# Sparse-attention decoder step: index scores of two query tiles on ScalarE and GpSimd instead of VectorE

### What is the reference?

```python
s = jnp.einsum('bqhe,bse->bqhs', qi, idx_keys)            # 8 index heads
score = jnp.einsum('bqhs,bqh->bqs', jax.nn.relu(s), wi) * IDX_SCALE
score = jnp.where(admissible[None], score, NEG)
_, idx = lax.top_k(score, topk)
```

### What does the change do?

For query tiles t = 2 and 3 ScalarE writes each head's ReLU to a buffer of its own (RS2 in the place of later query tiles, RS3 in the place of two key pages' slots). ScalarE then multiplies them with the query weights ("weigh"), tile 2 ahead of the ReLU of the sample scores, tile 3 behind the eviction of the sample scores DS and ahead of the next unit's high part. GpSimd adds the eight weighted products, seven additions a tile, each waiting for the one before, and all of them ahead of its clearing of QB and of its first low part. VectorE keeps tile 1, scales a tile's scores only before its first round, and runs 14 rounds ahead of the sample digits in place of 10. The key pages n = 6 and n = 7, which GpSimd loaded early, come later: n = 3 and 6 by GpSimd, three pages behind each low part, and n = 7 by ScalarE in units 9 and 10.

```diff
--- before.py
+++ after.py
@@ -60,7 +60,7 @@
 PLACES = 15
 
 
-KV_SPLIT = ((8, 8), (8, 8), (0, 0), (0, 8), (8, 8), (8, 8), (0, 8), (0, 8),
+KV_SPLIT = ((8, 8), (8, 8), (0, 0), (0, 8), (8, 8), (8, 8), (0, 8), (0, 0),
             (4, 6), (4, 6), (4, 6), (4, 6), (8, 8), (4, 6), (4, 6), (4, 6))
 V_HALF, V_LATE = (8, 10), (9, 11, 13, 14, 15)
 DIGITS, STEPS = 8, 3
@@ -329,6 +329,8 @@
         SQB = place("SQB", [P, TOK], at=rw + TOK)
         WQ = place("WQ", [P, 2, KT, P], F32R, at=0)
         WK = place("WK", [P, 2, KT, P], F32R, at=kw)
+        RS2 = place("RS2", [P, IDXH, 3 * P], at=8 * TOK)
+        RS3 = place("RS3", [P, IDXH, 4 * P], at=xw + 16640 + 4096)
         WBT = place("WBT", [P, NH, 512], F32R, at=xw + 16640)
         RNH = place("RNH", [P, 8, 4, P], F32R, at=xw + 16640)
         RNL = place("RNL", [P, 8, 4, P], F32R, at=xw + 16640 + 8 * 512)
@@ -417,6 +419,7 @@
         kit_mm, kit_ev = sem("kit_mm"), sem("kit_ev")
         seq_mm, seq_ev = sem("seq_mm"), sem("seq_ev")
         is_mm, is_relu, is_acc = sem("is_mm"), sem("is_relu"), sem("is_acc")
+        is_scaled, is_pool = sem("is_scaled"), sem("is_pool")
         qib_ready, ikn_ready = sem("qib_ready"), sem("ikn_ready")
         ds_mm, ds_relu, ds_sum = sem("ds_mm"), sem("ds_relu"), sem("ds_sum")
         ds_ev = sem("ds_ev")
@@ -663,18 +666,24 @@
                                             ALU.subtract).then_inc(lo_pool, 1)
 
 
-            for n in (6, 7):
-                for pg in range(NPG):
-                    load_page(pool, n, pg)
             numbers = page_numbers(pool, 1, V_HALF + V_LATE)
+            for t in (2, 3):
+                for h in range(1, IDXH):
+                    n = 7 * (t - 2) + h - 1
+                    pool.wait_ge(is_scaled, IDXH * (t - 2) + h + 1)
+                    if n:
+                        pool.wait_ge(is_pool, n)
+                    sc = SC[:, t - 1, 0:(t + 1) * P]
+                    nc.gpsimd.tensor_tensor(sc, sc, (RS2, RS3)[t - 2][:, h, :], ALU.add
+                                            ).then_inc(is_pool, 1)
             pool.wait_ge(ds_mm, 3)
             nc.gpsimd.memset(QB[:], 0.0).then_inc(z_qb, 1)
-            for pg in range(4):
-                load_page(pool, 3, pg)
+            pool.wait_ge(is_pool, 14)
+            pages = [(n, pg) for n in (3, 6) for pg in range(NPG)]
             for u in range(POOL_LO[0], A_OUT):
                 low_part(u, u % 2)
-                if u < POOL_LO[0] + 4:
-                    load_page(pool, 3, 4 + u - POOL_LO[0])
+                for n, pg in pages[3 * (u - POOL_LO[0]):][:3]:
+                    load_page(pool, n, pg)
             load_first_values(pool, 1, numbers)
             load_values(pool, 1, numbers)
             for u in range(A_OUT, POOL_LO[1]):
@@ -1638,16 +1647,29 @@
             act.wait_ge(kstat, 1)
             nc.scalar.activation(KSD[:], KMV[:, :, 1], ACT.Sqrt, bias=EPSC[:]).then_inc(ksd, 1)
             items = [(t, h) for t in range(1, QT) for h in range(IDXH)]
+
+            def weigh(t):
+
+                act.wait_ge(is_relu, IDXH * t)
+                for h in range(IDXH):
+                    rs = (RS2, RS3)[t - 2][:, h, :]
+                    nc.scalar.activation(SC[:, t - 1, 0:(t + 1) * P] if h == 0 else rs, rs,
+                                         ACT.Copy, scale=NAT[:, t, HD + h:HD + h + 1]
+                                         ).then_inc(is_scaled, 1)
+
             for u in range(STATIC_UNITS):
                 if u == 5:
                     for n, (t, h) in enumerate(items):
                         act.wait_ge(is_mm, n + 1)
-                        if n >= 2:
+                        if 2 <= n < IDXH:
                             act.wait_ge(is_acc, n - 1)
-                        nc.scalar.activation(RS[:, n % 2, 0:(t + 1) * P],
-                                             PS[:, 4 + n % 4, 0:(t + 1) * P], ACT.Relu
+                        if n == IDXH:
+                            act.wait_ge(toe_out, 16)
+                        to = RS[:, n % 2, 0:2 * P] if t == 1 else (RS2, RS3)[t - 2][:, h, :]
+                        nc.scalar.activation(to, PS[:, 4 + n % 4, 0:(t + 1) * P], ACT.Relu
                                              ).then_inc(is_relu, 1)
                 if u == 6:
+                    weigh(2)
                     numbers = page_numbers(act, 2, V_HALF + V_LATE)
                     for n, (c0, c1) in enumerate(((0, 512), (512, 1024), (1024, 1025))):
                         act.wait_ge(ds_mm, n + 1)
@@ -1657,11 +1679,14 @@
                     nc.scalar.activation(DS[:], PSF[:, 2048:2048 + 1025], ACT.Copy,
                                          scale=float(ISCALE)).then_inc(ds_ev, 1)
                     act.dma_start(ORD[:], io["ord"]).then_inc(ord_in, 16)
+                    weigh(3)
                 if u == A_OUT - 1:
                     load_first_values(act, 2, numbers)
                 act.wait_ge(unit_done, u + 1)
                 if u + 2 < A_OUT:
                     high_part(u + 2, u % 2)
+                if u == 8:
+                    act.wait_ge(is_pool, 7)
                 if u < 6:
                     nc.scalar.activation(UQ[:, u, :].rearrange("p (g t) -> p g t", g=2),
                                          banks(u % 2), ACT.Copy).then_inc(ev_act, 1)
@@ -1692,6 +1717,11 @@
                 if 6 <= u < 8:
                     with act.Fori(4 * (u % 2), 4 * (u % 2) + 4) as pg:
                         load_page(act, 2, pg)
+                if u == 9:
+                    act.wait_ge(is_pool, 14)
+                if 9 <= u < 11:
+                    with act.Fori(4 * (u - 9), 4 * (u - 9) + 4) as pg:
+                        load_page(act, 7, pg)
 
             nc.scalar.activation(PNEW[0:1, 0:1], EPSC[0:1, :], ACT.Exp)
             load_values(act, 2, numbers)
@@ -2425,23 +2455,22 @@
 
                 return V.tensor_scalar(mask, sc, -2.0e38, NEG, ALU.is_gt, ALU.mult)
 
-            for n, (t, h) in enumerate(items):
-                if n == 8:
-                    low_part(6, 0)
-                if n == 16:
-                    sample_queries()
-                dve.wait_ge(is_relu, n + 1)
-                w = (t + 1) * P
-                wi = NAT[:, t, HD + h:HD + h + 1]
+            for h in range(IDXH):
+                dve.wait_ge(is_relu, h + 1)
+                wi = NAT[:, 1, HD + h:HD + h + 1]
                 if h == 0:
-                    ins = V.tensor_scalar(SC[:, t - 1, 0:w], RS[:, n % 2, 0:w], wi, None, ALU.mult)
+                    ins = V.tensor_scalar(SC[:, 0, 0:2 * P], RS[:, 0, 0:2 * P], wi, None, ALU.mult)
                 else:
-                    ins = V.scalar_tensor_tensor(out=SC[:, t - 1, 0:w], in0=RS[:, n % 2, 0:w],
-                                                 scalar=wi, in1=SC[:, t - 1, 0:w],
+                    ins = V.scalar_tensor_tensor(out=SC[:, 0, 0:2 * P], in0=RS[:, h % 2, 0:2 * P],
+                                                 scalar=wi, in1=SC[:, 0, 0:2 * P],
                                                  op0=ALU.mult, op1=ALU.add)
                 ins.then_inc(is_acc, 1)
-                dve.wait_ge(is_acc, n + 1)
-            for t in range(1, QT):
+                dve.wait_ge(is_acc, h + 1)
+            low_part(6, 0)
+
+            def finish_scores(t):
+                if t > 1:
+                    dve.wait_ge(is_pool, 7 * (t - 1))
                 V.tensor_scalar(SC[:, t - 1, 0:t * P], SC[:, t - 1, 0:t * P], float(ISCALE), None,
                                 ALU.mult)
                 d = SC[:, t - 1, t * P:(t + 1) * P]
@@ -2459,6 +2488,8 @@
                     t, i, half = left.pop(0)
                     sc = SC[:, t - 1, 0:(t + 1) * P]
                     if half == 0:
+                        if i == 0:
+                            finish_scores(t)
                         after(V.max(MX8[:], sc))
                         continue
                     after(V.match_replace(sc, MX8[:], sc, TAKEN))
@@ -2474,8 +2505,11 @@
                                       accum_out=CNT[:]))
                 V.tensor_scalar(IND[:], CNT[:], TOPK_S - 0.5, None, ALU.is_ge).then_inc(r_ind, 1)
 
-            prompt_rounds(10)
+            prompt_rounds(6)
+            sample_queries()
+            prompt_rounds(7)
             low_part(7, 1)
+            prompt_rounds(1)
             dve.wait_ge(ds_ev, 1)
             for r in range(DIGITS):
                 if r:
```

### Where does the old version spend its time?

One profiled execution on the slowest core, in us unless ns is written; L12 is line 12 of the kernel. 1 busy time (PEld: TensorE's weight loads), 2 busy tenths in 40 slices (PEclk: granted clock), 3 DMA queues, 4 the chain that ended last, 5 costly groups with the idle time before them and its releaser, 6 DMA issues.

```text
span 1206.0 us, 24762 instructions
## 1 busy us (share of the span) xinstructions
PE 1162.5 (96%) x9294; PEld 1068.5 (89%) x9294; DVE 891.5 (74%) x1759; ACT 558.5 (46%) x1012; POOL 91.9 (8%) x141
## 2 busy tenths in 40 slices
PE   7999989999999999999999999899999999999995
PEld 3959845589999999999999988699999999999995
DVE  2279989847899588587677766778896795795676
ACT  2342148753664353343334566745652443543334
POOL 4424400200000000000410000000000000000000
PEclk9999999999999999999999999999999999999998
DMA  7699590044223223223433221042223332233222
GB/s 213 177 279 293 156 271 3 10 151 123 70 71 106 87 88 123 87 86 125 144 100 106 78 69 38 26 149 71 71 71 123 87 106 91 85 105 105 88 88 71
DMA packets 64048, 132.38 MB, mean 110 GB/s; under 512 B 7835, under 2 KB 36667, under 8 KB 63819
## 3 DMA queue, kind: packets, MB, share of 16 engines
q1 hardware_dynamic: 47899, 115.16, 30.4%
q10 hardware_dynamic: 12688, 9.31, 2.6%
q0 software_dynamic: 3360, 6.56, 1.7%
HBM read 126.46 MB, written 9.79 MB: 113 GB/s over the span
## 4 chain that ended last, share of the span: by engine, by line
PE 80%; DVE 15%; ACT 2%; issue 2%; DMA 0%; SPq 0%; ACTq 0%; DVEq 0%
PE PS L703 34%; PE PS L900 20%; PE PS L735 12%; PE PS L1206 3%; PE PS L1018 2%; PE PS L978 2%; DVE SC L2464 2%; PE PS L963 2%; PE PS L992 2%; DVE MX L2462 2%; DVE PB L2290 1%; DVE MSK L2473 1%; PE PS L1118 1%; DVE YA L2149 1%; PE PS L1038 1%
## 5 line engine op out<-in xcount | busy, mean ns | idle before, releaser
L703 PE MATMUL PS<-XH,WHI 128*128 128x260 f32 x1088 | 221.6, 285 | 0.7 <-DVE XL L2333 0.7
L703 PE MATMUL PS<-XH,WLO 128*128 128x260 f32 x1088 | 219.1, 283 | 0.0
L703 PE MATMUL PS<-XL,WHI 128*128 128x260 f32 x1088 | 218.8, 283 | 0.0
L703 PEld LDWEIGHTS PS<-XH,WHI 128*128 128x128 f32 x1088 | 167.5, 188 | 5.9 <-issue 4.8
L703 PEld LDWEIGHTS PS<-XH,WLO 128*128 128x128 f32 x1088 | 167.7, 188 | 0.0
L703 PEld LDWEIGHTS PS<-XL,WHI 128*128 128x128 f32 x1088 | 167.3, 188 | 0.0
L1268 ACT ACTIVATE WHI<-WRAW 128x1024 fp32r<-128x1024 f32 x72 | 76.2, 1059 | 177.8 <-PE PS L703 146.0
L1810 DVE TENSOR_TENSOR WLO<-WRAW,WHI 128x1024 fp32r<-128x1024 f32 x64 | 80.0, 1249 | 98.5 <-ACT WHI L1268 98.5
L900 PE MATMUL PS<-HH,RNH 128*128 128x260 f32 x384 | 109.1, 284 | 2.5 <-DVE RNL L1950 2.4
L900 PE MATMUL PS<-HH,RNL 128*128 128x260 f32 x384 | 108.4, 282 | 0.0
L900 PE MATMUL PS<-HL,RNH 128*128 128x260 f32 x384 | 108.3, 282 | 0.0
(11 more groups left out here) (349 smaller groups left out, 2798.8 us busy)
## 6 DMA issues: line engine op xcount, KB each, us to landing
WRAW<-wall SPq DMA_DIRECT2D x168, 512.0 KB, 3.6
bias_skewed<-bias_seq SPq DMA_DIRECT2D x4, 1280.0 KB, 17.1
BT<-bias_skewed ACTq DMA_DIRECT2D x3, 1024.0 KB, 9.1
X<-xT SPq DMA_DIRECT2D x4, 520.0 KB, 7.0
X<-xT SPq DMA_DIRECT2D x1, 2080.0 KB, 11.3
yT<-X SPq DMA_DIRECT2D x8, 260.0 KB
KVB<-cacheK SPq DMA_DIRECT2D x16, 128.0 KB, 3.2
KVX<-cacheK SPq DMA_DIRECT2D x16, 128.0 KB, 3.1
```

The lines of the kernel that those rows point to most:

```text
L703: mm = pe.matmul(PS[:, 2 * slot + g, 0:TG], tile, x[:, k, TG * g:TG * g + TG], start=(k == 0 and w is w_hi and x is hi), stop=(k == KT - 1 ...
```

### How fast was the old version?

| | before |
|---|---|
| median of 3 runs | 1207.48 us (1204.01 to 1210.04) |
| profiled execution | 1207.71 us, span 1206.0 us |
| TensorE busy | 1162.5 us (96%) |
| VectorE busy | 891.5 us (74%) |
| ScalarE busy | 558.5 us (46%) |
| GpSimd busy | 91.9 us (8%) |
| granted TensorE clock, mean | 0.993 |
| chain that ended last | TensorE 80%, VectorE 15%, ScalarE 2%, issue 2% |

### What did the forecast say?

TensorE was taken to bound the stage. Stall and ScalarE slip together make unit 8 8 to 9 us late, the attention steps return 1 to 2 us: net +7.5 us, 1215.0 us, range 1208.0 to 1220.5 us.

### What happened to the run time?

The kernel needs nearly the same time, 0.46% more.

| | before | after |
|---|---|---|
| median | 1206.8 us (1202.13 to 1214.11, 22 runs) | 1211.44 us (1209.23 to 1220.51, 22 runs) |
| ratio | 1 | 1.0046 (95% interval 1.0031 to 1.0061) |
| profiled execution, span | 1207.71, 1206.0 us | 1210.15, 1208.4 us |
| VectorE, GpSimd busy | 891.5, 91.9 us | 883.7, 105.0 us |

The kernel became slower by 0.46%, some 5.5 us (3.7 to 7.4 us by the interval). The ratio isn't the quotient of the two medians, which are 4.6 us apart. The two traces differ by only 2.4 us of span, since single executions scatter by more than that.

A forecast was written before the change was run, and what follows sets the result against it.

The forecast's parts named there:

- the order on GpSimd: Ahead of unit 8: tile 3's seven additions (9.5 us), clearing QB and the low part end at 111.6 us, stalling TensorE 5.9 us.
- VectorE's relief: In unit 5 with the index products: TensorE runs nearly gapless, so relieving VectorE there returns almost nothing.
- The page loads behind the low parts: On GpSimd: three page issues behind each low part just fit in a unit.
- the slip on ScalarE: Before the SR ReLUs: tile 2's weighing delays them by about 3.5 us, and the sums, DS and all behind by some 3 us.
- the return: In the attention steps: four rounds taken out give back 1 to 2 us, as TensorE is idle only 1.5 of 20 us.
- The strongest way to the other side: Behind unit 8: VectorE-bound digits absorb the delay, attention steps return all four rounds, and the time ends at 1203 us, faster.

### Why was the prediction right in its direction and range, and wrong in some of its steps?

The forecast was 1215.0 us (1208.0 to 1220.5), slower by 7.5 us. Measured were 1211.44 us and a ratio of 1.0046, slower by some 5.5 us (3.7 to 7.4 us): the same direction and inside the range, but just within the 0.5% where the forecast put a chance of 0.29, behind the 0.62 for slower by more.

**The main cause.** The additions given to GpSimd cost the time. The seven of tile 3, 9.88 us in the trace, a clearing of 1.92 us and the low part of unit 8's weights, 2.89 us, run there without a gap up to 110.8 us, and TensorE, which needs that low part for unit 8, waits 5.31 us for it. While the additions run, they also hold up small instructions of VectorE on which TensorE waits. Two runs bear this out from both sides. With the additions of tile 3 left out (its scores are then those of one head), and GpSimd's other work in an order that keeps the low parts in time, the ratio to the kernel before was 1.0009 (0.9995 to 1.0024). With nothing but eight such additions and a clearing of 512 elements put into the kernel before, ahead of that low part, it was 1.0046 (1.0022 to 1.0069), the ratio of the change itself. How the loss divides between the late low part and VectorE is not shown: with the low parts in time the ratio was lower both times, 1.0031 beside 1.0046 in the changed kernel and 1.0026 beside 1.0046 in the kernel before with additions, but the intervals overlap.

**Right: the order on GpSimd.** The forecast saw that GpSimd must add ahead of the low part, and expected from that chain alone a low part at 111.6 us and a stall of 5.9 us. The trace has 110.8 and 5.31 us. It sized an addition of 512 elements at 1.35 us, a little under twice a piece of 256 elements (2.85 us for four, so 1.43 us); the seven took 9.88 us, 1.41 us each, in place of 9.5 us. What made up for it is that the sample scores started 1.3 us earlier than before (82.7 beside 84.0 us), where the forecast expected almost nothing back from VectorE's relief. Over the five traces of kernels with the change this lead is 0.2 to 1.5 us. The page loads behind the low parts fit too: behind unit 8's start no wait for GpSimd stands among TensorE's.

**Wrong: the slip on ScalarE.** The forecast added some 3 us because the weighing of tile 2, eight multiplications of 0.5 us each, would go on top of the 5.8 us in which ScalarE read page numbers. It did not. The ReLUs of the sample scores behind it started at 90.84 us, where they had started at 91.22 us before, and TensorE's products that sum them at 91.78 us in place of 93.04 us. The reading is done by ScalarE's sequencer, from 83.2 to 90.8 us, and goes on while instructions handed over before it still wait or execute. With the reading put ahead of the weighing, a gap of 6.15 us stood there with nothing running, the ReLUs started at 95.16 us, and TensorE waited 3.45 us for them. The Trainium skill's page "Advanced Engine Details and Errata", section "Engine Queue Depths", gives ScalarE a queue of 8 instructions on this chip. The trace agrees only roughly: when the first number was read at 83.2 us, an eviction and the eight weighings, nine instructions, had been handed over and not begun. How many more could have been is not shown by any run here.

**Missing: the clock behind the wait.** The first half of unit 8 ran with pairs of products at 0.64 us instead of 0.40 us, the granted clock at 0.54 in the 5 us from 109 us, where it was 1.00 before the wait. From its first digit's product to the one in its middle passed 5.6 us (110.86 to 116.49) in place of 3.2 us (105.68 to 108.85), so this cost some 2.5 us. The same came behind the 4.4 us wait in the kernel before with eight additions, at 0.50, and behind the 3.45 us wait of the run with the page numbers first, at 0.69 and 0.63 in two stretches. A wait of TensorE of that length is to be priced with this beside it.

**Missing: what GpSimd's additions do to VectorE.** VectorE finds the sample queries' threshold digit by digit, and TensorE needs each digit's result at a given point. VectorE's one-element instructions with two inputs, which lie on this chain, took 1.21 us instead of 0.16 us and ended with the addition. With the additions spread out so that no low part was late, TensorE waited 3.9 us for digits in place of 1.5 us before, and the ratio was still 1.0031 (1.0012 to 1.0051); with seven idle additions spread out in the kernel before it was 1.0026 (1.0014 to 1.0039). So the stall need not be all of the loss, and getting rid of it did not make the change pay. The Trainium skill's page "SBUF — State Buffer", section "Who interferes with whom", says that a VectorE instruction with two SBUF inputs contends with a GpSimd instruction that reads SBUF, over a port pair that only one of them can hold at a time. The trace agrees: the one-input instruction at 98.82 us took 0.15 us under the same additions, the two-input one at 99.20 us was only done at 100.41 us, when the addition that had started at 99.11 us ended.

**Not decided: the return.** The forecast gave 1 to 2 us back for four rounds of the prompt's key search that are taken out of the attention. With 14 or 10 rounds ahead of the digits, the additions spread out, the ratios were 1.0031 and 1.0029, and the traces from sample queries to last mask product 96.0 and 96.6 us. But the trace with 14 rounds lost 1.7 us of this to a lower granted clock (0.70 between 150 and 155 us) that the other did not have. So the traces allow some 2.3 us, and the times can't tell it from nothing.

**How the sum still came close.** That was in part luck: the slip of 3 us that did not occur and the 2.5 us of the lower clock that were left out nearly cancel. The forecast had unit 8 late by 8 to 9 us; its start came 5.2 us late and its middle 7.6 us. Some is given back behind it. TensorE in the kernel before waited twice for digits in unit 10, by 0.77 and 0.76 us, and after the change it did not wait there; the search ended 5.7 us late. At the last mask product it was 3.3 us, and 2.4 us at the end, but that last part is not explained by the change alone. The first products of the sample queries took 1.7 us less after the change (3.6 us from 152.5 us beside 5.3 us from 146.8 us), as low granted clocks fall between 145 and 155 us in the trace before and between 165 and 175 us in the one after; where such stretches fall differs from trace to trace. The strongest way to the other side, the digits absorbing the delay and the attention returning all four rounds, was not what happened in its first part: 5.7 us were left at the end of the digits.

### What carries over to other kernels?

Before work is given to an idle engine, lay out what that engine must still deliver and when: 8% busy said nothing about the 2 us to spare ahead of unit 8's low part, with 9.9 us of additions in front. Then ask what the new instructions do to the other engine even when they are in time, first of all long GpSimd instructions beside a chain of tiny two-input VectorE ones. And price a wait of TensorE of several microseconds together with the slower products behind it.

### What did the runs show of the hardware?

- GpSimd adds two 128x512 fp32 operands in 1.30 us and holds up a two-input VectorE instruction on one element for as long, 1.21 us instead of 0.16 us. VectorE's max of eight and match-and-replace of 384 elements stayed at 0.55 and 0.54 us beside two such additions (in the changed kernel with the additions spread out).
- ScalarE's sequencer read 14 page numbers in 7.6 us (83.2 to 90.8 us), some 0.54 us each, and eight instructions of 0.5 us handed over before ran in that time free of charge.
- Behind a TensorE wait of 4.4 and of 5.3 us the granted clock was 0.50 and 0.54 in a stretch of 5 us, in the kernel before with eight additions and in the changed kernel. Behind 3.5 us, with the page numbers first, it was 0.69 and then 0.63. The pairs of products took 0.64 us instead of 0.40 us in all three.
- A low granted clock is no proof of a long wait: in the kernel before it was 0.76 and 0.90 in the two stretches of 5 us from 145 us, where TensorE was busy for 4.63 and 5.00 us and its longest wait by the profile was 0.4 us.
